# The first six low-part subtractions of expert weights, moved from GpSimd to VectorE

**Trace summary.** The page is one execution under the profiler, slowest core; times in us unless marked ns, Lnnn a source line. Parts: engine busy times, 40 slices in busy tenths (PEclk is TensorE's granted clock), DMA queues, the critical chain, the costliest instruction groups (busy, mean ns, idle before and its releaser), DMA issues.

```text
span 1527.3 us, 19175 instructions
## 1 busy us (share of the span) xinstructions
PE 1318.6 (86%) x6355; PEld 1101.0 (72%) x6355; DVE 1020.4 (67%) x1218; ACT 773.8 (51%) x922; POOL 313.1 (21%) x189
## 2 busy tenths in 40 slices
PE   1699999989999998989982379999999999999920
PEld 0567787878888886878872368888888888888810
DVE  6977570035566664345456649888888888888837
ACT  5311233234444444433223048778887878887732
POOL 2622221111111111432004211111111111110044
PEclk9999999999999998999995589999999999999965
DMA  9446212221111234453336239999999999999774
GB/s 358 138 154 224 77 48 64 102 76 62 62 62 62 73 106 182 148 193 122 124 111 247 83 134 418 424 416 411 416 413 415 412 416 412 413 412 416 274 291 173
DMA packets 121088, 349.12 MB, mean 229 GB/s; under 512 B 10374, under 2 KB 60614, under 8 KB 96476
## 3 DMA queue, kind: packets, MB, share of 16 engines
q1 hardware_dynamic: 104880, 289.89, 49.5%
q10 hardware_dynamic: 9260, 33.60, 5.5%
q0 software_dynamic: 6912, 25.17, 4.3%
HBM read 306.67 MB, written 41.96 MB: 228 GB/s over the span
## 4 chain that ended last, share of the span: by engine, by line
PE 81%; DVE 8%; issue 3%; DMA 2%; ACT 2%; POOL 2%; SPq 0%; POOLq 0%; ACTq 0%; DVEq 0%
PE bank L823 77%; PE bank L1083 2%; DVE acc L1222 1%; POOL yo L1839 1%; DMA adab<-in_w_ada_dram 1%; PE bank L1108 1%; POOL Y L1827 1%; DMA hn_d<-hn 1%; ACT gt L467 1%; DVE xt L1243 1%; DVE wol L1480 1%; DVE rs__133 L1578 1%; DVE val L1272 0%; DVE ov L1362 0%; DVE acc L1224 0%
## 5 line engine op out<-in xcount | busy, mean ns | idle before, releaser
L1643 DVE TENSOR_TENSOR el<-raw,eh 128x2048 fp32r<-128x2048 f32 x186 | 417.2, 2284 | 34.5 <-ACT eh L467 34.4
L467 ACT ACTIVATE eh<-raw 128x2048 fp32r<-128x2048 f32 x192 | 356.4, 1910 | 0.5 <-ACT yy L467 0.5
L823 PE MATMUL bank<-hnh,wh 128*128 128x512 f32 x576 | 230.5, 400 | 0.5
L823 PE MATMUL bank<-hnh,wl 128*128 128x512 f32 x576 | 228.6, 397 | 0.0
L823 PE MATMUL bank<-hnl,wh 128*128 128x512 f32 x576 | 227.7, 395 | 0.0
L823 PE MATMUL bank<-eh,xTh 128*128 128x512 f32 x512 | 206.5, 403 | 1.4 <-DVE xTl L1647 1.4
L823 PE MATMUL bank<-el,xTh 128*128 128x512 f32 x512 | 200.2, 391 | 0.0
L1745 POOL TENSOR_TENSOR wl<-raw,wh 128x1024 fp32r<-128x1024 f32 x44 | 109.9, 2499 | 431.2 <-ACT wh L467 431.2
L823 PE MATMUL bank<-eh,xTl 128*128 128x512 f32 x512 | 158.9, 391 | 0.0
L1802 POOL COPY idxc<-idxt 128x1 int32 (+1 forms) x32 | 50.1, 1564 | 437.1 <-PE bank L1083 410.5
L823 PEld LDWEIGHTS bank<-hnh,wh 128*128 128x128 f32 x576 | 109.0, 189 | 29.7 <-issue 8.0
(11 more groups left out here) (262 smaller groups left out, 2170.2 us busy)
## 6 DMA issues: line engine op xcount, KB each, us to landing
raw<-in_w_exp_gate_dram SPq DMA_DIRECT2D x64, 1024.0 KB, 7.5
raw<-in_w_exp_up_dram SPq DMA_DIRECT2D x64, 1024.0 KB, 8.5
raw<-in_w_exp_down_dram SPq DMA_DIRECT2D x64, 1024.0 KB, 6.8
adab<-in_w_ada_dram SPq DMA_DIRECT2D x24, 1024.0 KB, 10.0
y_d<-yy ACTq DMA_DIRECT2D x32, 512.0 KB, 8.1
raw<-in_w_in_dram SPq DMA_DIRECT2D x40, 256.0 KB, 3.1
spill<-gt ACTq DMA_DIRECT2D x20, 512.0 KB, 2.8
raw<-in_w_gate_dram SPq DMA_DIRECT2D x32, 256.0 KB, 4.9
```

The source lines that it names most:

```text
L467: return nc.scalar.activation(out_, in_, f, **kw)
L823: return nc.tensor.matmul(dst, l, r, start=start, stop=stop, **kw)
L1643: V.tensor_tensor(el[:, slot], raw6[:, slot], eh[:, slot].bitcast(F32), ALU.subtract).then_inc(Z["s_plo"], 1)
```

**Old kernel.**

| what | value |
|---|---|
| time, median of 3 runs | 1528.03 us (1527.45 to 1528.49) |
| span of the profiled execution | 1527.3 us |
| TensorE matmul (PE) busy | 1318.6 us, 86% |
| VectorE (DVE) busy | 1020.4 us, 67% |
| ScalarE (ACT) busy | 773.8 us, 51% |
| GpSimd (POOL) busy | 313.1 us, 21% |
| chain that ended last, by engine | PE 81%, DVE 8% |
| one `el` subtraction on VectorE (L1643), mean of 186 | 2284 ns |
| one `el` subtraction on GpSimd (L1795), median of 6 | 4506 ns |
| share of DMA busy in the last 15 slices, most of them | 9 tenths |

**Task.**

```python
def hierarchical_moe(h, ...):
    p_g = jax.nn.softmax((hf @ w_rg + b_rg), axis=-1)
    p_top_g, g_idx = lax.top_k(p_g, 1)                      # one group of 4
    ...
    p_top_e, e_local = lax.top_k(jax.nn.softmax(e_sel, axis=-1), MOE_TOP_K)   # 2 of its 8 experts
    ...
    dest = pstart[e_sorted] + jnp.arange(A) - start[e_sorted]   # slot of each (token, expert)
    row_tok = jnp.full((P,), N).at[dest].set(tok_flat[order])   # the slot table
    xb = x_pad[row_tok].reshape(n_blocks, MOE_BLOCK, D)         # gather of rows
    def expert_block(args):
        xblk, e = args
        return (jax.nn.silu(xblk @ w_gate_e[e]) * (xblk @ w_up_e[e])) @ w_down_e[e]
    ...
```

**Patch.** The loop of six subtractions leaves GpSimd. VectorE does them instead: two between the end of its routing chain and its wait for the slot table, two behind the copy of the slot table, one between the two splits of expert 0's rows and those of expert 1's, and one behind the latter. VectorE's wait for all six in the step of expert 1 goes, since it makes them itself.

```diff
@@ vector @@
+            lo(0, 0)
+            lo(1, 1)
             dve.wait_ge(Z["s_slots"], 1)
             V.tensor_copy(idxt[0:BLK, 0:NCOL], A[2][0:BLK, 0:NCOL]).then_inc(Z["s_tabd"], 1)
...
-            for e in range(2):
-                for q in range(2):
-                    x_low(e, e, q)
+            lo(2, 2)
+            lo(3, 3)
+            for q in range(2):
+                x_low(0, 0, q)
+            lo(4, 4)
+            for q in range(2):
+                x_low(1, 1, q)
+            lo(5, 5)
...
                 a_prod(e - 1, 1 - b)
-                if isinstance(e, int) and e == 1:
-                    dve.wait_ge(Z["s_plo"], 6)
                 l_(2)
@@ gpsimd @@
-            for n in range(6):
-                pool.wait_ge(Z["s_phi"], n + 1)
-                PL.tensor_tensor(el[:, n], raw6[:, n], eh[:, n].bitcast(F32), ALU.subtract).then_inc(Z["s_plo"], 1)
```

More of the change, by code:

```diff
@@ L1636, in _ @@
             V.tensor_copy(ovt[0:1, 1:1 + NOV], ovf[0:1, 0:NOV]).then_inc(Z["s_tabd"], 1)
-            dve.wait_ge(Z["s_slots"], 1)
-            V.tensor_copy(idxt[0:BLK, 0:NCOL], A[2][0:BLK, 0:NCOL]).then_inc(Z["s_tabd"], 1)
             def lo(n, slot):
@@ L1643, in lo @@
                 V.tensor_tensor(el[:, slot], raw6[:, slot], eh[:, slot].bitcast(F32), ALU.subtract).then_inc(Z["s_plo"], 1)
+            lo(0, 0)
+            lo(1, 1)
+            dve.wait_ge(Z["s_slots"], 1)
+            V.tensor_copy(idxt[0:BLK, 0:NCOL], A[2][0:BLK, 0:NCOL]).then_inc(Z["s_tabd"], 1)
             def x_low(cnt, b, q):
```

**After the run.** New time over old: 0.990, so faster.

The changed kernel takes 1513.74 us (median of 4 runs, 1511.84 to 1515.67) against 1528.26 us of the kernel before in the same comparison: a ratio of 0.990, 95% interval 0.9886 to 0.9914. It is 14.5 us faster, where 20 us were forecast, and lies 1.2 us above the range given.

What follows compares the result with a forecast made beforehand. TensorE waits for VectorE in the router tail, then bounds the expert loop, so moving its first matmul moves the end. 1528.0 - 24.7 + 0.4 + 2.3 + 1.6 + 0.3 = 1507.9; predicted 1508 us, 1504.5 to 1512.5 in 8 of 10.

Steps and rivals of the forecast that it cites:

- What the move frees: Router tail on VectorE: eight small operations beside GpSimd's subtractions fall from 26.7 to 2.0 us, giving back 24.7 us.
- two of VectorE's new subtractions were nearly hidden in its wait for the slot matmuls: Before the slot table: two subtractions of 2.28 us each nearly fit VectorE's 4.12 us wait, costing about 0.4 us.
- GpSimd's index copy: Before the first gather: small copy meets the third subtraction, 1.29 us instead of 0.18; with descriptors, 2.3 us.
- The gather among weight loads: First gather shares DMA engines with released weight loads; best landing 4.2 us, median 8.1; cost about 1.6 us.
- The sixth subtraction: Expert 1: holds it up some 1.8 us, but TensorE waited 1.52 us for xTl anyway; cost 0.3 us.
- The feared overload of VectorE in the expert loop: VectorE passes 13.7 us on to TensorE, gather 8 us or more late: 1529 to 1531 us; unlikely, slower 0.02.

**Why the forecast had the direction right and the size wrong.**

The forecast was 1508 us, 20 us faster; measured were 1513.74 us, 14.5 us faster. The gain was forecast rightly, but the costs that the move brings were put at 4.2 us behind the slot table and came to 10.6.

**What the move frees: right.** The forecast was 24.7 us off VectorE's routing chain (the small operations that lead to the slot table), because they stood behind GpSimd's big ones. Measured: the eight operations held off went from 26.7 to 2.0 us, and two of VectorE's new subtractions were nearly hidden in its wait for the slot matmuls (0.2 us, forecast 0.4). TensorE's small matmuls within the chain, at a granted clock of 0.64 instead of 0.53, gave another 0.8 us, which the forecast did not have. So the stretch from the start of the routing chain to the copy of the slot table went from 59.7 to 34.3 us. This is the main cause of the outcome. It is shown both ways: with GpSimd's six subtractions put back beside the changed kernel, the operations took 26.7 us again and the kernel 1538.57 us against 1530.61 of the kernel before; with the same subtractions of the kernel before cut in quarters, the two-input operations took about a quarter each and the kernel 1518.53 us against the same 1530.61. The Trainium skill, "SBUF — State Buffer", section "SBUF: two separate sides", says that VectorE and GpSimd share a pair of ports under an exclusive lock, held for a whole instruction, which on VectorE's side concerns operations with two SBUF inputs or in a 2-port performance mode. The trace agrees: a two-input 128x64 operation takes 4.2 us, the one-input reduction beside it 0.22. A one-input TENSOR_SCALAR was held off too where the subtractions were cut in quarters (1.20 us against 0.17); in which mode it ran no run shows.

**GpSimd's index copy: right mechanism, too small.** Before the gather, GpSimd copies a column of the slot table. The forecast put 2.3 us for the delay of this copy and of the gather instruction behind it, from a copy of 1.29 us seen in the expert loop. The copy took 4.38 us, waiting out not one subtraction of VectorE but two in a row, and the gather was issued 4.2 us later behind the slot table. With VectorE waiting for the copy before its third subtraction, it took 0.18 us.

**The gather among weight loads: right mechanism, too small.** The forecast was 1.6 us for sharing the DMA engines, between the best landing of 4.2 us and the median of 8.1. The gather took 8.28 us to TensorE's first transpose against 4.47: 3.8 us more. It met the full stream of loads that the freed buffers had let out from 845.45 us on, and so took the loop's median and not a middle value. With these loads held until the gather had landed, it took 4.32 us. The Trainium skill, "DMA: Bandwidth & Descriptors", section "Queues, rings and completion order", has each DMA engine take turns between its queues; the gather that lands at half its speed beside the loads agrees with that.

**The sixth subtraction: this step failed.** VectorE made the last of the six behind the splits of expert 1's rows. The forecast held that TensorE's wait for it would only stand in for TensorE's 1.5 us wait for the transposed rows' low part, and cost 0.3 us. The waits did trade places. But behind this one the granted clock, 1.00 before the two waits, was 0.60 over 4.3 us, so mostly at the lower level, and the 24 matmuls of that half took 7.18 us instead of 5.57. The forecast had no term for that. With the subtraction made earlier, the clock stayed at 1.00 and 2.1 us from expert 1's first transpose to the end came back, 1.6 of them in these matmuls.

**Sum.** Given back were 4.2 + 3.8 + 0.5 + 2.1 = 10.6 us (index copy, gather, expert 0, sixth subtraction) where 2.3 + 1.6 + 0.3 = 4.2 were forecast behind the slot table; 25.3 - 10.6 = 14.7 us, and 14.5 were measured. The 0.5 us are expert 0's gate and up matmuls, which stayed at the lower clock some 1.2 us longer; the forecast had no term for them either. With the index copy let first, the loads held and the sixth subtraction made early, all in one kernel, it took 1504.03 us against 1529.17. The feared overload of VectorE in the expert loop did not come: one expert's step on VectorE is 17.75 us in both kernels (943.35 to 961.10 us, and 943.23 to 960.97).

Left open: why the stretch ahead of the routing chain varies by 5 us from one profiled run to another, which blurs the times of the smaller edits; and why the clock rises sooner or later in expert 0's gate and up matmuls, which took 15.0 to 16.5 us over the profiles without following any single edit.

**What to carry to other kernels.**

A large instruction of GpSimd beside a chain of small ones of VectorE cost the chain about one such instruction for each two-input link here, and nothing for the reductions, so move it, or cut it small: quarters alone shortened the chain by 10 us. When the large work goes to VectorE, look for the small GpSimd operation that a DMA hangs on, and let it pass first. And look at what the freed buffers release: loads whose first piece was not needed for over 35 us delayed by 4 us the one gather that TensorE was waiting for.

**What the hardware showed that was not expected.**

- A 128x1 copy on GpSimd took 4.38 us beside two VectorE subtractions in a row, and 2.18 us, the length of one, in the kernel where GpSimd repeated its old six subtractions: the turn does not always change at the first boundary between instructions.
- GpSimd's gather instruction took 2.42 us beside a VectorE subtraction, 1.13 without.
- A wait of 1.57 us of TensorE for a subtraction, close behind one of 1.42 us, was followed by the lower granted clock while the matmuls ran (0.57 over the next 4 us, and 0.57 to 0.64 in the three other kernels that kept this order). In the kernel before, the two waits, 1.41 and 1.52 us, had a half of 24 matmuls between them, and the clock stayed at 1.00 through that half.
